# Splitting the squares and the chunk stores of the turning norms between VectorE and ScalarE

## The diff under test

In `norm_transpose` every second tile (1, 3) is squared by ScalarE, and every second chunk (1, 3, 5, 7) is stored by VectorE. VectorE waits for ScalarE's squares ahead of the reciprocal root, and TensorE waits, for a bank, on the engine that stores from it. All six norms are changed.

```diff
             elif gains:
                 vector_gains(k, dve, *gains).then_inc(gained, 1)
-            for t in range(n):
-                if needs and t % TT == 0:
+            for t in range(0, n, 2):
+                if needs:
                     dve.wait_ge(k.loaded[needs[t // TT]], 16)
                 st(dve, dve.scalar_tensor_tensor(out=xn[t], in0=tiles[t], scalar=1.0, in1=tiles[t],
                                                  op0=ALU.mult, op1=ALU.mult, accum_out=ss[:, t:t + 1]))
+            dve.wait_ge(*squared.at(len(on_act)))
             st(dve, dve.tensor_scalar(v, ss, 1.0 / D, EPS, ALU.mult, ALU.add))
             rsqrt(k, dve, v, r, tmp)
...
             if fresh:
                 vector_gains(k, dve, *gains).then_inc(gained, 1)
+            if gains:
+                dve.wait_ge(gained, 1)
+            elif needs:
+                dve.wait_ge(k.loaded["columns"], 16)
+            for c in range(1, C, 2):
+                dve.wait_ge(*full.at(c + 1))
+                for s in range(len(affine)):
+                    ps, scale, shift = affine_of(s, c)
+                    if shift is None:
+                        last = dve.tensor_scalar(hts[s][:, c, :], ps, scale, None, ALU.mult)
+                    else:
+                        last = dve.tensor_scalar(hts[s][:, c, :], ps, scale, shift, ALU.mult, ALU.add)
+                last.then_inc(stored[1].sem, 1)
...
                 if c >= 4:
-                    pe.wait_ge(*free.at(c - 3))
+                    pe.wait_ge(*stored[c % 2].at(c // 2 - 1))
...
         @block.scalar
         def _(act):
+            for t in on_act:
+                if needs:
+                    act.wait_ge(k.loaded[needs[t // TT]], 16)
+                act.activation(xn[t], tiles[t], ACT.Square, accum_out=ss[:, t:t + 1]).then_inc(squared.sem, 1)
             if needs:
                 act.wait_ge(k.loaded["columns"], 16)
             for a in range(*span):
                 mods.scalar(act, a)
             if gains:
                 act.wait_ge(gained, 1)
-            for c in range(C):
+            for c in range(0, C, 2):
                 act.wait_ge(*full.at(c + 1))
-                for s, (scale, shift) in enumerate(affine):
-                    last = act.activation(hts[s][:, c, :], k.ps[:, c % 4, s * T:s * T + T], ACT.Identity,
-                                          scale=scale[:, c:c + 1], bias=0.0 if shift is None else shift[:, c:c + 1])
-                last.then_inc(free.sem, 1)
+                for s in range(len(affine)):
+                    ps, scale, shift = affine_of(s, c)
+                    last = act.activation(hts[s][:, c, :], ps, ACT.Identity, scale=scale,
+                                          bias=0.0 if shift is None else shift)
+                last.then_inc(stored[0].sem, 1)
```

More of the change, by code:

```diff
@@ L164, in setup @@
     k.cx = k.big[:, R_CTX:R_CTX + 2048].rearrange("p (a d) -> p a d", a=TT)
-    k.shared = {n: Shared(k.sem(n)) for n in ("tile_full", "tile_free", "rows_normed", "chunk_turned", "chunk_stored",
+    k.shared = {n: Shared(k.sem(n)) for n in ("tile_full", "tile_free", "rows_normed", "rows_squared", "chunk_turned", "chunk_stored",
+                                             "chunk_stored_vector",
                                              "diag_made", "row_full", "row_kept")}
@@ L335, in norm_transpose, with affine_of @@
     n = len(tiles)
-    normed, full, free = (k.shared[s] for s in ("rows_normed", "chunk_turned", "chunk_stored"))
+    normed, squared, full = (k.shared[s] for s in ("rows_normed", "rows_squared", "chunk_turned"))
+    stored = [k.shared[s] for s in ("chunk_stored", "chunk_stored_vector")]
     ss, v, r, tmp = (k.small[:, 4 * j:4 * j + n] for j in range(4))
+    on_act = range(1, n, 2)
+    def affine_of(s, c):
+        scale, shift = affine[s]
+        return k.ps[:, c % 4, s * T:s * T + T], scale[:, c:c + 1], None if shift is None else shift[:, c:c + 1]
     gained = k.sem(f"{name}_gained") if gains else None
@@ L399, in norm_transpose @@
         retire(k)
-    normed.base, full.base, free.base = normed.base + n, full.base + C, free.base + C
+    normed.base, full.base, squared.base = normed.base + n, full.base + C, squared.base + len(on_act)
+    for side in stored:
+        side.base += C // 2
 def rows_of(buf):
```

## What the kernel has to compute

```python
def rms_norm(x, g):
    xf = x.astype(jnp.float32)
    y = xf * lax.rsqrt(jnp.mean(xf * xf, axis=-1, keepdims=True) + EPS)
    return (y * g.astype(jnp.float32)).astype(x.dtype)

def modulate(h, shift, scale):
    return h * (1 + scale) + shift

# first block: projections and three attentions, then 16,384 small experts (peer_ffn)
h = rms_norm(x, g_mix);  mem_h = rms_norm(mem, g_mem)
...
h2 = rms_norm(x, g_ffn); x = x + peer_ffn(h2, ...)
# second block, two layers: a scan mixer, then 16 experts (expert_choice_ffn), on x and on ctx
h_lat = modulate(rmsnorm(x, norm_mix_g[i]), mod_l[0], mod_l[1])
...
h_lat = modulate(rmsnorm(x, norm_ffn_g[i]), mod_l[3], mod_l[4])
x = x + mod_l[5] * expert_choice_ffn(h_lat, ...)
```

## Baseline

| | before |
|---|---|
| median of 3 runs | 3001.41 us (2998.95 to 3009.22) |
| the profiled execution: its own time, its span | 2994.73 us, 2992.7 us |
| TensorE matmuls, busy | 2244.9 us (75%) |
| VectorE, busy | 1319.8 us (44%) |
| ScalarE, busy | 455.1 us (15%) |
| GpSimd, busy | 805.5 us (27%) |
| DMA over the span | 966.32 MB, mean 323 GB/s |
| granted TensorE clock, mean | 0.871 of full speed |

### Profiler output for the unedited kernel

How to read it: one execution, slowest core, us unless ns; L and a number is a source line. 1 busy time by engine, 2 the same in 40 slices (tenths; PEclk the granted TensorE clock), 3 DMA queues, 4 the chain that set the end, 5 groups by cost and what they waited for, 6 DMA issues and landing times. The chain is left out here.

```text
span 2992.7 us, 26852 instructions
## 1 busy us (share of the span) xinstructions
PE 2244.9 (75%) x9906; PEld 1086.2 (36%) x9906; DVE 1319.8 (44%) x2759; ACT 455.1 (15%) x944; POOL 805.5 (27%) x884
## 2 busy tenths in 40 slices
PE   7976797847656666658997988888889986656554
PEld 4544343715212222215564323222245543222221
DVE  3487344879995887766453112111231322001011
ACT  1332101212210111102232300000021322000000
POOL 2425432557777777770100000000000000000000
PEclk9985798979868876789998999999999997777887
DMA  9989999799999999996441499999952455999997
GB/s 371 392 291 347 383 377 340 269 359 393 379 352 367 377 370 376 355 350 237 159 181 57 169 407 410 410 410 410 404 216 85 169 194 219 409 409 408 409 410 288
DMA packets 294478, 966.32 MB, mean 323 GB/s; under 512 B 22369, under 2 KB 23521, under 8 KB 294241
## 3 DMA queue, kind: packets, MB, share of 16 engines
q1 hardware_dynamic: 182754, 562.20, 48.6%
q0 software_dynamic: 111616, 402.71, 36.1%
HBM read 896.67 MB, written 68.16 MB: 322 GB/s over the span
## 5 line engine op out<-in xcount | busy, mean ns | idle before, releaser
L2386 PE MATMUL ps<-big 128*32 128x256 f32 (+1 forms) x4608 | 596.7, 526 | 216.5 <-DMA big<-in_moe_w_up_dram 79.4
L451 PE MATMUL ps<-big 128*128 128x512 f32 (+3 forms) x1712 | 584.8, 501 | 24.4 <-PEq L339 8.2
L1850 PE MATMUL ps<-big 128*128 128x512 f32 x512 | 329.3, 787 | 222.0 <-ACT big L1868 122.2
L2386 PEld LDWEIGHTS ps<-big 128*32 128x32 f32 (+1 forms) x4608 | 223.0, 136 | 574.0 <-issue 306.0
L451 PEld LDWEIGHTS ps<-big 128*128 128x128 f32 (+1 forms) x1712 | 321.1, 191 | 274.4 <-issue 247.2
L1903 DVE SCALAR_TENSOR_TENSOR big<-big 128x1024 f32<-128x1024 f32 x256 | 313.3, 1225 | 100.3 <-DMA big<-peer_rows,big 87.6
L1803 POOL DMA_INDIRECT big<-in_peer_v_dram,big x256 | 312.0, 1219 | 121.8 <-issue 73.1
L1796 POOL DMA_INDIRECT big<-peer_rows,big x256 | 279.2, 1091 | 99.0 <-issue 76.8
L1850 PEld LDWEIGHTS ps<-big 128*128 128x128 f32 x512 | 116.4, 245 | 400.1 <-issue 264.6
L2486 DVE TENSOR_TENSOR big<-big,ps 128x512 f32<-128x512 f32 (+1 forms) x32 | 17.7, 554 | 506.1 <-issue 369.2
L612 POOL DMA_DIRECT2D peer_rows<-big x256 | 149.6, 592 | 313.4 <-DVE big L624 295.5
(11 more groups left out here) (344 smaller groups left out, 2001.8 us busy)
## 6 DMA issues: line engine op xcount, KB each, us to landing
big<-in_moe_w_gate_dram SPq DMA_DIRECT2D x64, 2048.0 KB, 23.7
big<-in_moe_w_up_dram SPq DMA_DIRECT2D x64, 2048.0 KB, 22.5
big<-in_moe_w_down_dram SPq DMA_DIRECT2D x64, 2048.0 KB, 23.6
big<-in_peer_u_t_dram POOLq DMA_DIRECT2D x64, 1024.0 KB, 11.6
peer_rows<-big POOLq DMA_DIRECT2D x256, 256.0 KB, 6.9
big<-in_ada_w_dram SPq DMA_DIRECT2D x24, 2048.0 KB, 7.9
big<-in_mlstm_w_in_dram SPq DMA_DIRECT2D x12, 2048.0 KB, 15.8
big<-in_w_in_dram SPq DMA_DIRECT2D x8, 2048.0 KB, 20.3
```

The source lines that it names most:

```text
L451: last = pe.matmul(bank(i), lhsT, rhs, start=(j == 0), stop=(j == len(t.pairs) - 1))
L1850: last = pe.matmul(k.ps[:, 4 + 2 * t + half, :], diag[n // 2 % 4], v_buf[n % NV][:, 512 * half:512 * half + 512], start=(n < PER and n % G ...
L2386: last = pe.matmul(k.ps[q * M:q * M + M, bank, 0:W], lhsT(kc), w4[s][:, c, q * W:q * W + W], start=(kc == 0), stop=(kc == C - 1), skip_gro ...
```

## Measured

Run time stayed within half a per cent, down by 0.31%.

The changed kernel takes 2992.69 us (median of 22 runs, 2985.86 to 3005.58) against 3002.30 us for the kernel before on the same chips (median of 22 runs, 2992.94 to 3016.27). The ratio is 0.9969, with a 95% interval of 0.9956 to 0.9982. That is 9.3 us less (0.0031 x 3002.3), and anything from 5.4 to 13.2 us is in the interval. The profiled execution took 2990.43 us, with a span of 2988.4 us and a mean granted clock of 0.863.

What follows compares the result with a forecast made beforehand. It took the six norms as serial passages in which TensorE hardly works. Their savings summed to 14.5 us, less 1 us for handovers and weights not landed, giving 2988 us, between 2980 and 2997 in 8 of 10 cases.

Steps and rivals of the forecast that it cites:

- The forecast's sum for the passages, 14.5 us: All six norms' savings from split squares and stores together, 14.5 us, before 1 us off for handovers and weights not landed.
- That a shorter passage moves everything behind it forward: In each of six serial norms TensorE hardly works, so what is cut there should move everything behind it forward.
- That half the series of squares goes, 1.2 us with two tiles and 2.4 us with four: Squares in the norms: ScalarE takes about as long per tile as VectorE's 1.22 us, so sharing saves half the series.
- That the stores, done by two engines, end close behind the transposes: Stores in m0_norm: with both engines they end about 0.9 us behind the last transpose, instead of 2.28 us.
- 3.6 us as forecast: b_norm: nothing from squares, but its 7.39 us of stores shrink to 3.8 us, saving 3.6 us.
- 3.8 forecast: m0_norm: 2.4 us from squares plus 1.4 us from stores, 3.8 us saved.
- 1.7 forecast: m1_norm: squares hidden behind its modulations, but stores halved, 1.7 us saved.
- The first norm, forecast at 2.3 us: First norm: about 2.3 us saved, as the second input tile arrives late but the 1.28 us table load moves ahead.
- a_norm, forecast at 1.2 + 0.7 us for squares and stores: a_norm: 1.2 us saved from squares and 0.7 us from stores.
- The rival to slower, twelve more table loads, two for each norm's Square: Six norms: 12 x 1.28 us = 15.4 us of table loads against 14.5 saved, about 3003 us; slower by over 0.3%: 0.04.

## Looking back

### Why the prediction was right in its direction, and too high in its size

The main cause of the outcome is that each of six norms is a serial passage (from its first square to the first matmul behind it) in which TensorE mostly waits, and the passages became 13.9 us shorter together (92.9 to 79.0 us), of which the time shows 9.3 us (ratio 0.9969, interval 5.4 to 13.2 us). The forecast was 2988 us, 13.4 us less than before; measured were 2992.69 us. The forecast's sum for the passages, 14.5 us, is near their 13.9 us partly by luck: the first norm gained 1.2 us more and a_norm 1.8 us less than its term, and the two nearly cancel.

**That a shorter passage moves everything behind it forward.** Right. With 25.2 us added to the norm ahead of the expert gather the kernel took about 22.5 us longer than the changed kernel, and with 24.8 us added to the norm ahead of the last experts about 23.4 us, each give or take about 7 us. Neither the gathers nor the weight stream made up for a late start. That all of a change is carried isn't resolved by this: 15 to 30 us would fit both.

**That half the series of squares goes, 1.2 us with two tiles and 2.4 us with four.** Right where nothing else ran beside them. From the first square to the first transpose x2 went from 5.72 to 4.45 us and m0_norm from 8.24 to 5.72 us. ScalarE's square took 1.05 us plus 0.19 us of readout (the forecast had at most 1.2 us) and was never the later one. In b_norm and m1_norm the modulations hid the squares, as forecast (m1_norm 6.82 us both before and after). With the squares alone split, the passages of those first four norms were 6.5 us shorter, but the time (ratio 0.9998, 0.9982 to 1.0015) didn't resolve it.

**That the stores, done by two engines, end close behind the transposes.** Right. In m0_norm the last store ended 1.1 us behind the last transpose, where 0.9 us was forecast; VectorE's piece took 539 ns and not 475. In b_norm sixteen store instructions went from 7.39 to 4.11 us, and the passage from 21.14 to 17.53 us, 3.6 us as forecast. m0_norm gained 4.1 us (3.8 forecast) and m1_norm 1.4 us (1.7 forecast). With the stores alone split the kernel was at 0.9975 of the time before (0.9961 to 0.9990), or 7.5 us, with 6.8 us off the passages. By the passages the stores are the larger half; the ratios of the two halves alone overlap and don't settle it.

**The first norm, forecast at 2.3 us.** Too low for this trace: 18.48 to 14.98 us. In three other traces with the same code of this norm it was 15.17, 15.93 and 16.20 us, so 2.3 to 3.5 us. The table load of 1.28 us did move ahead of the stores; it ran from 4.98 us, while the first input was still on its way (it landed at 5.72 us), and came almost for free. The Trainium skill ("ScalarE: Activation LUTs", section "What ACT_TABLE_LOAD costs") states 1283 ns for the load, which the trace has to the nanosecond, and about 1380 ns of drain beside it; here the square starts at 6.28 us, right behind the load's end, and no further 1.4 us stands in the trace, so the measurement decides.

**a_norm, forecast at 1.2 + 0.7 us for squares and stores. This is the step that failed: it gained 0.1 us** (11.00 to 10.89). The sum counted VectorE, ScalarE and TensorE only. SyncE issues four weight loads of 2 MB in the same block; the last issue ended at 1375.71 us, 1.22 us behind the last store, and the next matmul started 0.52 us behind it. Before the change SyncE ended 0.48 us ahead of the stores (1365.28 against 1365.76), so it couldn't be seen there as a wait, though it was in the trace:

```profile
1355.37 9.91 SPq L267 DMA_DIRECT2D big<-in_mlstm_w_in_dram  x4
...
1362.01 3.75 ACT L387 ACTIVATE big<-ps,mod,small 128x256 f32<-128x256 f32 x8 [23.69 <-PE ps L373]
1366.09 0.99 PEld L451 LDWEIGHTS ps<-big 128*16 128x16 f32 x6 [1.71 <-issue]
1366.12 1.24 PE L451 MATMUL ps<-big 128*16 128x256 f32 x5 [1.50 <-PEq L339]
```

With two of the loads issued one block later the same norm took 9.55 us, 1.45 us less than before. This miss explains a_norm, but not why the time moved by less than the passages did.

**The rival to slower, twelve more table loads, two for each norm's Square.** It fell: 56 table loads before and after.

**What stays open.** The passages add up to 13.9 us and the ratio says 9.3 us. The interval's end, 13.2 us, nearly reaches the passages. Two effects of the granted clock stand outside the passages. Behind x2 the first result of the next matmuls came 3.73 and 5.44 us after their start in two traces of the kernel before, and 6.05, 5.98 and 5.96 us in three of the changed kernel (another one, with twenty squares more in x2, had 3.73), which would give back 0.5 to 2.3 us. The granted clock of that stretch in the changed kernel was

```profile
514.00:519.00 5.00, 4.64 (x11) 3.77 (x12) 4.56 (x4) 0.00 (x0) 0.62 (x2) 0.50 0.78 312
```

(columns: stretch, length, busy us and count of PE, PEld, DVE, ACT and POOL, granted clock, DMA share, GB/s), so the lower level, 1.2 GHz, against 1.00 (2.4 GHz) and 0.65 (part of the stretch at each level) in the two traces of before:

```profile
518.00:523.00 5.00, 4.35 (x20) 3.89 (x21) 4.28 (x4) 0.67 (x2) 0.33 (x1) 1.00 0.64 250
```

```profile
519.00:524.00 5.00, 4.99 (x15) 4.13 (x16) 4.62 (x4) 0.00 (x0) 0.97 (x2) 0.65 0.55 220
```

As the kernel before differs from itself here, a systematic loss isn't shown. The Trainium skill ("TensorE: Matmul & The Clock Gate", Part 1) says that the number of slow matmuls at a kernel's start varies from run to run; at this start inside the kernel the two traces of before, at 1.00 and 0.65, do so too. The other effect, behind b_norm, goes the other way and is told below. The expert gather stage, from the first matmul behind x2 to a_norm's first square, alone varied by 15.9 us between two traces of the kernel before (836.5 and 852.4 us), so the missing 4 us can't be placed by single traces. One candidate is that stage: all six traces with the change or a part of it had the long one (850.5 to 854.8 us). If the changed kernel met the short one less often, it would give back a part of the gain; no run here shows how often either kernel meets it.

### What to carry to other kernels

A passage in which one engine works and the rest wait can count at the end, however busy the engines are on average: in this kernel 25 us put into one came out as 22.5 and 23.4 us, each give or take about 7 us. When such a passage is shortened, list every engine of its block, the one that issues DMAs too; the one that ended half a microsecond earlier before may end last afterwards. And with a stage that varies by 15 us from run to run, compare the passages in the traces, and the times only over many runs.

### What the runs showed of the hardware that was not expected

SyncE's issue of a 2 MB load took 0.37 and 0.57 us for the first two, but 3.80 and 5.24 us for the third and fourth in a row in a_norm (1366.63 to 1370.43 and 1370.47 to 1375.71 us), and the block ended behind the last of them. With the third and fourth issued in the next block, from 1373.77 us on, they took 0.37 and 0.58 us.

With the stores split, TensorE's clock was also higher behind b_norm. In that norm its transposes ended 2.93 us ahead of the last store before, and 1.03 us after; from the next block's start the granted clock was 0.82 and 0.68 in two traces of the kernel before (stretch, length, busy us and count of PE, PEld, DVE, ACT and POOL, granted clock, DMA share, GB/s)

```profile
2193.70:2203.00 9.30, 9.30 (x18) 4.06 (x19) 1.82 (x5) 0.56 (x2) 0.35 (x1) 0.82 0.92 317
```

```profile
2209.30:2219.00 9.70, 9.70 (x16) 4.17 (x17) 1.82 (x5) 0.00 (x0) 0.42 (x1) 0.68 0.91 322
```

and 1.00, so 2.4 GHz throughout, in the changed kernel:

```profile
2196.10:2205.00 8.90, 8.90 (x21) 4.00 (x22) 1.82 (x5) 1.80 (x3) 0.36 (x1) 1.00 0.92 320
```

The first result of that block came 8.81 and 10.21 us after its first matmul in the kernel before, 10.22 us with the squares alone split, and 7.14 us in each of the five traces with split stores. This is 1.7 to 3.1 us that no row of the norm itself shows. From TensorE's last transpose to that first matmul it was 3.3 us in the three traces without split stores and 1.4 to 1.8 us in the five with them; that this shorter wait is the reason is likely and not shown. The stretch from that matmul to m1_norm's first square took 260.4 to 260.9 us in the three and 257.5 to 259.1 us in the five.
